# Ten row buffers in place of eleven, and a third buffer for weight slabs

**Profiler page.** One profiled execution on the slowest core, in us unless ns is written; L12 is line 12 of the kernel. 1 busy time (PEld: TensorE's weight loads), 2 busy tenths in 40 slices (PEclk: granted clock), 3 DMA queues, 4 the chain that ended last, 5 costly groups with the idle time before them and its releaser, 6 DMA issues.

```text
span 2430.7 us, 28417 instructions
## 1 busy us (share of the span) xinstructions
PE 1701.5 (70%) x10316; PEld 840.4 (35%) x10316; DVE 1541.8 (63%) x3961; ACT 709.0 (29%) x1733; POOL 854.1 (35%) x775
## 2 busy tenths in 40 slices
PE   5999588765567666757675788988687555655555
PEld 2554355431233223423331344545354111211112
DVE  2235466667777767666666776775476676767663
ACT  2270222221333334322112444532331212221212
POOL 0000134343444434333434333333244444444441
PEclk8999898888888888778877798989799877767866
DMA  8874399999999999999999999999699999999994
GB/s 308 333 304 193 143 421 421 417 421 421 421 421 420 415 421 414 387 421 421 420 422 420 380 410 405 406 408 422 263 421 422 421 421 421 416 422 421 416 422 166
DMA packets 138571, 938.81 MB, mean 386 GB/s; under 512 B 19104, under 2 KB 24736, under 8 KB 24768
## 3 DMA queue, kind: packets, MB, share of 16 engines
q0 software_dynamic: 110592, 805.36, 80.1%
q1 hardware_dynamic: 22752, 127.62, 13.2%
q10 hardware_dynamic: 5088, 4.02, 0.6%
HBM read 934.30 MB, written 2.63 MB: 385 GB/s over the span
## 4 chain that ended last, share of the span: by engine, by line
DMA 41%; PE 34%; DVE 14%; issue 4%; ACT 4%; POOL 3%; ACTq 1%; SPq 0%; POOLq 0%; DVEq 0%
DMA arena<-in_peer_uv,idx 39%; PE psum L1226 14%; DVE arena L1550 6%; PE psum L941 4%; PE psum L975 4%; PE psum L1065 3%; POOL arena L599 3%; PE psum L1142 2%; PE psum L1055 1%; ACT diag L881 1%; PE psum L909 1%; DMA wbuf<-in_ada_w 1%; PE psum L1014 1%; PE psum L1179 1%; PE psum L1121 1%
## 5 line engine op out<-in xcount | busy, mean ns | idle before, releaser
L599 POOL DMA_INDIRECT arena<-in_peer_uv,idx x768 | 850.1, 1107 | 1531.7 <-PE psum L1226 1055.7
L1550 DVE SCALAR_TENSOR_TENSOR arena<-arena,xtok 128x1024 f32<-128x1024 f32 x768 | 933.7, 1225 | 589.7 <-DMA arena<-in_peer_uv,idx 581.9
L1226 PE MATMUL psum<-arena,diag 64*64 64x512 f32 x6144 | 947.8, 758 | 511.6 <-ACT diag L881 476.4
L1226 PEld LDWEIGHTS psum<-arena,diag 64*64 64x64 f32 x6144 | 277.9, 167 | 1045.3 <-issue 1038.8
L875 ACT ACTIVATE gelu<-dots 128x4 f32<-128x4 f32 x192 | 39.4, 205 | 1287.8 <-DVE arena L1550 1287.7
L881 ACT ACTIVATE diag<-ident,wts 128x64 f32<-128x64 f32 x768 | 213.0, 338 | 81.7 <-DVE wts L1563 81.5
L975 PE MATMUL psum<-arena,wbuf 128*128 128x256 f32 (+1 forms) x1024 | 197.4, 350 | 6.3 <-ACT arena L645 6.3
L975 PEld LDWEIGHTS psum<-arena,wbuf 128*128 128x128 f32 x1024 | 166.0, 204 | 69.9 <-issue 55.0
L875 ACT ACT_TABLE_LOAD x75 | 96.2, 1283 | 1.3
L1065 PE MATMUL psum<-wbuf,arena 128*128 128x256 f32 x384 | 91.0, 391 | 6.0 <-DMA wbuf<-in_gla_w_in 6.0
L991 PE MATMUL psum<-keys,arena 128*128 128x128 f32 x192 | 35.9, 333 | 72.7 <-ACT arena L652 69.2
(11 more groups left out here) (223 smaller groups left out, 1636.6 us busy)
## 6 DMA issues: line engine op xcount, KB each, us to landing
wbuf<-in_peer_wq SPq DMA_DIRECT2D x24, 1024.0 KB, 9.3
wbuf<-in_gla_w_in SPq DMA_DIRECT2D x24, 1024.0 KB, 9.3
arena<-in_ada_w SPq DMA_DIRECT2D x17, 1024.0 KB, 7.3
wbuf<-in_ada_w SPq DMA_DIRECT2D x16, 1024.0 KB, 9.3
arena<-in_peer_uv,idx POOLq DMA_INDIRECT x768, 15.2
keys<-in_ada_w SPq DMA_DIRECT2D x8, 1024.0 KB, 8.2
wbuf<-in_gla_w_out SPq DMA_DIRECT2D x8, 1024.0 KB, 10.0
score_p<-in_ada_w SPq DMA_DIRECT2D x7, 1024.0 KB, 7.5
```

The costliest lines, as they stand in the source:

```text
L599: pool.indirect_dma_start(row[n % RS], None, rows_of, bass.IndirectOffsetOnAxis(ap=rows[:, j:j + 1], axis=0)).then_inc(row_in[n % RS], 16)
L1226: mm = pe.matmul(acc[a][i * CH:(i + 1) * CH, cc], diag[m % TOPK % DS][r, :], row[m % RS][r, D + half * 512:D + (half + 1) * 512], start=first,
L1550: dve.scalar_tensor_tensor(row[n % RS][:, 0:D], row[n % RS][:, 0:D], 1.0, x_of[t], ALU.mult, ALU.mult, accum_out=dots[i2][:, i:i + 1]).the ...
```

**Starting point.**

- time, median of 3 runs: 2426.13 us (2422.33 to 2426.63)
- the profiled execution's own time: 2432.49 us
- its span in the profile: 2430.7 us
- PE busy: 1701.5 us (70%)
- VectorE busy: 1541.8 us (63%)
- GpSimd busy: 854.1 us (35%)
- ScalarE busy: 709.0 us (29%)
- queue of the gathers: 805.36 MB in 768 gathers, 80.1% of 16 engines' span
- queue of the slabs and other direct loads: 127.62 MB, 13.2%

**Task.**

```
q = (xt @ wq).reshape(T, 8, 2, 128)
v1, i1 = top_k(q[:, :, 0] . k1, 16);  v2, i2 = top_k(q[:, :, 1] . k2, 16)
sc, pos = top_k(v1[..., :, None] + v2[..., None, :], 16)      # over the 256 sums
eid, gate = the expert's number i1*128 + i2 at pos, softmax(sc)
ub = take(u_tab, eid);  act = gelu(einsum('td,thkd->thk', x, ub))
vb = take(v_tab, eid);  out = einsum('thk,thkd->td', gate * act, vb)
```

**Modification.** The ring has ten buffers. The space of the eleventh, at the same place in `arena`, becomes a third slab buffer beside the two of `wbuf`. A slab is now loaded when the slab three before it has been used. The first load into the new buffer waits until all pieces of the normed input of layer 0 are written (`h_ready` at 32), since `arena` holds intermediate tensors of that stage there.

```
-RS, DS = 11, 8
+RS, DS, WB = 10, 8, 3
...
-        RING, WORK, HP = 0, RS * 2 * D, RS * 2 * D + 4096
+        RING, WORK, HP = 0, (RS + 1) * 2 * D, (RS + 1) * 2 * D + 4096
...
-        w_flat = [wbuf[:, i * 2048:(i + 1) * 2048] for i in range(2)]
+        w_flat = [wbuf[:, i * 2048:(i + 1) * 2048] for i in range(2)] + [arena[:, RS * 2 * D:(RS + 1) * 2 * D]]
...
-        w_in = [sem(f"w_in{i}") for i in range(2)]
+        w_in = [sem(f"w_in{i}") for i in range(WB)]
...
                     if k == 1:
                         wait_used(LAST_IN[3])
-                    if k >= 2:
-                        name, i, *at = ITEMS[k - 2]
+                    if k == 2:
+                        sp.wait_ge(sem("h_ready"), 32)
+                    if k >= WB:
+                        name, i, *at = ITEMS[k - WB]
                         wait_filled(sp, *(("query", i, *at) if name == "wq" else (name[4:] if name != "gla_out" else
                                                                                   name, i, *at)))
-                    sp.dma_start(w_flat[k % 2], src).then_inc(w_in[k % 2], 16)
+                    sp.dma_start(w_flat[k % WB], src).then_inc(w_in[k % WB], 16)
...
-                pe.wait_ge(w_in[k % 2], 16 * (k // 2 + 1))
-                return w_slab[k % 2]
+                pe.wait_ge(w_in[k % WB], 16 * (k // WB + 1))
+                return w_slab[k % WB]
```

**Effect.** Run time went up by 0.74%.

The changed kernel takes 2443.7 us (median of 6 runs, 2438.68 to 2451.61) against 2427.9 us before (6 runs, 2422.33 to 2434.3). The ratio is 1.0074, with a 95% interval of 1.0059 to 1.0089: about 16 us slower, and above the stated range of 2420 to 2441 us.

A forecast was written before the change was run, and what follows sets the result against it. The prediction took the gathers, which fill the DMA engines, to bound the kernel. A loss of 8 us at dips less 3.5 us from the third slab made 4.5 us slower; it forecast 2430.5 us, range 2420 to 2441 us.

The forecast's parts named there:

- The gathers bound the kernel, and a row is worth 2.5 us: In quiet stretches the 16 DMA engines are full at 423 GB/s, so a 1.05 MB row costs about 2.5 us.
- One buffer less takes one row out of the slack: Gathers take 15.2 us (median) to land, 5.3 us at best; one buffer less takes 2.5 us out of the difference.
- Most stretches have that to spare: In most stretches of the kernel the gathers' slack covers the 2.5 us of the lost row.
- Only the stretches that fell short already lose more: At drains of a tile and the sample's GLA, up to 2.5 us each, 7.5 us; with weaker dips about 8 us.
- weaker dips: Lesser shortfalls of the queue, as the one at share 1.00 and 408 GB/s, lose perhaps 3 us together.
- The third slab gives back 3.5 us: 2.5 us from a slab moved ahead of the first gather, about 1 us from slab waits near the output projections.
- The other side: Dips come from TensorE's waits for drains and slabs; earlier slabs shorten them, about 2421 us; chance of faster 0.2.
- shared dips: Neighbouring dips share part of the loss, which makes it 8 us and not about 10 us at most.

**Why the prediction had the direction right and the size wrong.**

The change made the kernel about 16 us slower, 2427.9 to 2443.7 us (ratio 1.0074, 1.0059 to 1.0089). **The cause is the lost row buffer:** with ten buffers and the slab buffers left at two the kernel took 2453.9 us, ratio 1.0118 (1.0083 to 1.0153); with eleven buffers and the third slab, in space made free by cutting the keys, it took 2421.14 us against 2423.06 us for eleven and two with the same cut. One gather less is in flight, so where TensorE frees rows late the DMA engines, which bound the kernel, run short, and what they lose is not made up. The loss sits in two places: beside the queries of layer 0 the first 128 rows lost 9.6 us in place of 1.3 us, and beside the GLA of the sample rows 400 to 495 lost 14.8 us in place of 8.3 us (lost is the time between two landings, less the bytes moved in it at 422 GB/s).

- *The gathers bound the kernel, and a row is worth 2.5 us.* Right. In quiet stretches the queue moves 421 to 423 GB/s in both kernels, and rows 544 to 639 lost 0.4 us with eleven buffers and with ten.
- *One buffer less takes one row out of the slack.* Right: the median from issue to landing fell from 15.2 to 12.8 us, and to 10.7 us with nine buffers.
- *Most stretches have that to spare.* **This is the step that failed.** Slack was taken as the time from issue to landing less the least ever seen, 5.3 us, as if the engines stayed full until the queue was empty. They don't: with three transfers outstanding (issued and not yet landed) their mean busy share was 0.92 before and 0.94 after, with two 0.81 and 0.85, with one 0.44 and 0.50. The early stretch, where a gather between 300 and 500 us took at least 9.1 us, seemed to have one row of 2.5 us to spare, and its loss was put at nothing. With ten buffers the least there was 5.9 us, and rows 0 to 127 lost 9.6 us in place of 1.3 us.
- *Only the stretches that fell short already lose more: 2.5 us each at two drains of a tile and in the sample's GLA, 3 us in weaker dips, 8 us in all.* Too small, and partly in the wrong places (in a drain a tile's sums leave PSUM and TensorE transposes them). The ring alone cost 25 us by the medians (ratio 1.0118, so 20 us at the low end of the interval). The GLA of the sample lost 6.5 us more, and 9.2 us more with the two slab buffers of before, as the shortage recurs: each of its six blocks of 16 rows lost 1.9 to 2.9 us after the change. The two drains did not grow: they went from 4.9 to 3.7 us (rows 256 to 271) and from 6.2 to 2.0 us (rows 384 to 399). Their dips were read as a ring too short. But over eight traces the three drains of layer 0 lost 3.7 to 8.6 us where the granted clock of their transposes was 0.50, and 0.1 to 4.3 us where it was 0.84 to 1.00. For each of the three drains all losses at the higher clock lay below all at the lower, and at the same clock ten or nine buffers lost about as much as eleven. The first drain's rise from 0.1 to 4.8 us came with a clock of 0.50 too; with the ring alone shortened and a clock of 0.90 it lost 0.8 us.
- *The third slab gives back 3.5 us.* Of this, 2.5 us for the slab that moved ahead of the first gather is seen in the traces: 866.8 MB passed between the first and the last landing of a gather before, and 865.7 MB after, one slab less. In the times, with ten buffers, the medians say about 10 us (2453.9 to 2443.7 us), but the intervals of the two ratios overlap, 1.0083 to 1.0153 and 1.0059 to 1.0089, and the two kernels were not run side by side. With eleven buffers it was 2 us, not to be told from nothing. That the slab is worth more where the ring is short is likely, but not shown.
- *The other side: the lost row is not missed, and earlier slabs shorten the dips, for 2421 us.* The waits of TensorE for GLA slabs did go, from 17.7 us to none, but they had all stood under full DMA engines, and the row was missed.

So the direction came from a mechanism that held, a lost row outweighing an early slab. That the sum came out slower owed something to luck: 5 of its 10.5 us of loss, before shared dips were taken off, were put on drains that did not grow, and the early stretch, which lost 8.3 us more, was not in it.

That it is TensorE's lateness which empties the shorter queue was tested in the early stretch. With half of the matmuls of layer 0's queries left out, the ten-buffer kernel lost 2.0 us in rows 0 to 127 and took 2437.04 us, while the eleven-buffer kernel took 2426.65 us. The price of the change fell from 15.8 to 10.4 us by the medians, so the queries of layer 0 account for about a third; the intervals of these times leave that share wide. That the GLA of the sample holds most of the rest is read from the traces, and no run took its work away. That the clock makes the loss of a drain is read from the traces as well, and no run set it. The spans of the two traces differ by 8.1 us where the medians differ by 15.8 us, so the sums by stretch give places, not sizes.

The Trainium skill, "DMA: Bandwidth & Descriptors", section "Anatomy of one DMA", gives a transfer a fixed cost of about 2 us beside the movement of its data. An estimate from that page for 1.05 MB would be 2.0 + 2.4 = 4.4 us. The trace has 5.3 us at least between issue and landing, and the measurement decides. The trace agrees that a lone transfer takes far longer than the 2.5 us at which rows follow one another in a full queue, so several must be outstanding.

**What to carry to other kernels.**

Where a queue of transfers bounds the kernel, count slack in transfers outstanding and not in the time above the shortest latency: build the table of time and engine share by number outstanding, and ask what happens when it moves down by one. The last buffers of a ring don't cost in proportion: from eleven rows with two slab buffers to ten and on to nine with three, the time went from 2428 to 2444 and 2490 us. Before a ring gives space to a prefetch, look at what the prefetch is waited for in the stretch that bounds the end: here all of those waits stood under a full queue. Before a dip in one trace is charged to a short buffer, look for it in other traces and at the clock beside it: the dips at the drains came and went with the granted clock.

**What the hardware showed beside what was expected.**

In the two main traces transfers of 1 MB did not fill the 16 DMA engines three at a time: their busy share was 0.92 to 0.94 with three outstanding, and 0.99 only with four. The Trainium skill, "DMA: Bandwidth & Descriptors", section "Bandwidth", lists one transfer of 1 MB at 78% of the peak and of 16 MB at 97%. The traces agree that 1 MB at a time falls short, at 0.44 to 0.50 with one outstanding, counted from its issue to its landing. Part of that is time in which no packet moved: 2.9 us of the 8.8 us with one outstanding before, and 3.4 us of 10.8 us after.

The same 32 transposes at a drain of layer 0 took 7.09 us at a granted clock of 0.50 and 3.79 to 4.43 us at 0.84 to 1.00. Beside them the gathers of rows 256 to 271 lost 3.7 to 4.9 us in four traces at the lower clock and 0.1 to 0.6 us in four at the higher.
